# Three of eight double steps of each norm on GpSimd, and squares taken and added two blocks at a time

## The diff under test

GpSimd does the product of `branch` with the scale for the groups that begin at blocks 6, 10 and 14, in all six norms, into two SBUF buffers (`step`, `scaled`). It can't read the scale in PSUM as VectorE does, so VectorE copies it to SBUF (`swapped`) after the first add. VectorE still adds these groups to `h`. In the five norms before a product ScalarE squares two blocks in one instruction (512 columns) and GpSimd adds pairs into `pair_sums`, a sum of two halves; `stat_pre` sums both. Between the adds GpSimd does its three steps, in a fixed order.

```diff
+POOL_STEPS = (6, 10, 14)
...
+        square_pairs, pair_sums, pool_steps = (sq, source), y, (step, scaled)
...
                 pe.wait_ge(sem("square_added"), squares_pre(n) + KB)
-                sum_over_features(sum_sq[:, :], "stat_done")
+                column_sums(pair_sums[:, 0, :], True, False)
+                column_sums(pair_sums[:, 1, :], False, True).then_inc(sem("stat_done"), 1)
...
                     input_high(n, b)
-                    square(h[:, b, :], squares_pre(n) + b, b, lambda: None)
+                    if b % 2:
+                        act.wait_ge(sem("square_added"), squares_pre(n) + max(b - 3, 0))
+                        nc.scalar.activation(square_pairs[b // 2 % 2][:, :, :], h[:, b - 1:b + 1, :], ACT.Square)\
+                            .then_inc(sem("squared"), 2)
...
+            def pool_step(m, i):
+                b = POOL_STEPS[i]
+                if i == 0:
+                    pool.wait_ge(sem("scale_copied"), m + 1)
+                if i > 1:
+                    pool.wait_ge(sem("h_ready"), KB * m + POOL_STEPS[i - 2] + 2)
+                pool.wait_ge(sem("gained"), KB * m + b + 2)
+                nc.gpsimd.tensor_tensor(pool_steps[i % 2][:, :, :], branch[:, b:b + 2, :],
+                                        swapped[:, :].unsqueeze(1).to_broadcast([P, 2, TOKENS]), ALU.mult)\
+                    .then_inc(sem("pool_stepped"), 1)
+
+            def add_pairs(k0, first, last):
+                for j in range(first, last):
+                    pool.wait_ge(sem("squared"), k0 + 2 * j + 2)
+                    pool.wait_ge(sem("square_added"), k0 + 2 * j if j > 1 else k0)
+                    nc.gpsimd.tensor_tensor(pair_sums[:, :, :], square_pairs[0][:, :, :] if j == 1 else pair_sums[:, :, :],
+                                            square_pairs[j % 2][:, :, :], ALU.add)\
+                        .then_inc(sem("square_added"), 4 if j == 1 else 2)
+
+            def steps_and_squares(m, n):
+                pool_step(m, 0)
+                add_pairs(squares_pre(n), 1, 2)
+                pool_step(m, 1)
+                add_pairs(squares_pre(n), 2, 4)
+                pool_step(m, 2)
+                add_pairs(squares_pre(n), 4, 8)
...
-                add_squares(squares_pre(m + 1))
+                steps_and_squares(m, m + 1)
...
+            for i in range(len(POOL_STEPS)):
+                pool_step(NORMS - 1, i)
...
+                    if b in POOL_STEPS:
+                        k = POOL_STEPS.index(b)
+                        stepped = pool_steps[k % 2][:, :, :]
+                        if late:
+                            xs_low(n, late.pop(0))
+                        dve.wait_ge(sem("pool_stepped"), len(POOL_STEPS) * m + k + 1)
+                    else:
...
+                    if b == 0:
+                        V.tensor_copy(swapped[:, :], extra[:, 0:TOKENS]).then_inc(sem("scale_copied"), 1)
```

More of the change, by code:

```diff
@@ L1200, in _ @@
                 root(7 + 8 * l)
-                add_squares(squares_pre(4 + l))
+                steps_and_squares(3 + l, 4 + l)
                 for i in range(7):
@@ L1257, in norm @@
                 late = []
-                for i, (b, width) in enumerate(NORM_GROUPS):
+                stepped_blocks, ring = (KB - 2 * len(POOL_STEPS)) * m, 0
+                for b, width in NORM_GROUPS:
                     scale = extra[:, 0:TOKENS].unsqueeze(1).to_broadcast([P, width, TOKENS])
[L1260 to L1266, removed]
+                    stepped = score[ring % 2][:, 0:width * TOKENS].rearrange("p (a t) -> p a t", a=width)
+                    if b in POOL_STEPS:
[5 more added lines that the diff above has]
+                    else:
+                        dve.wait_ge(sem("gained"), KB * m + b + width)
+                        V.tensor_tensor(stepped, branch[:, b:b + width, :], scale, ALU.mult)\
+                            .then_inc(sem("step_ready"), width)
+                        stepped_blocks, ring = stepped_blocks + width, ring + 1
+                        if late:
+                            xs_low(n, late.pop(0))
+                        dve.wait_ge(sem("step_ready"), stepped_blocks)
                     V.tensor_tensor(h[:, b:b + width, :], h[:, b:b + width, :], stepped, ALU.add)\
                         .then_inc(sem("h_ready"), width)
+                    if b == 0:
+                        V.tensor_copy(swapped[:, :], extra[:, 0:TOKENS]).then_inc(sem("scale_copied"), 1)
                     for i in late:
```

## What the kernel has to compute

```python
hn = rmsnorm(h, norm_mix_pre[layer])
...
h = h + rmsnorm(mix, norm_mix_post[layer])
f = squared_relu_mlp(rmsnorm(h, norm_mlp_pre[layer]), w_up[layer], w_down[layer])
h = h + rmsnorm(f, norm_mlp_post[layer])
```

## The kernel as it stood

| | before |
|---|---|
| median of three runs | 3085.49 us |
| the profiled execution, its span | 3082.19 us, 3080.5 us |
| TensorE busy | 3022.8 us (98%) |
| VectorE busy | 2186.4 us (71%) |
| ScalarE busy | 1458.7 us (47%) |
| GpSimd busy | 281.1 us (9%) |

### Its profile

How to read it: one execution, slowest core, us unless ns; L and a number is a source line. 1 busy time by engine, 2 the same in 40 slices (tenths; PEclk the granted TensorE clock), 3 DMA queues, 4 the chain that set the end, 5 groups by cost and what they waited for, 6 DMA issues and landing times. The chain is left out here.

```text
span 3080.5 us, 48069 instructions
## 1 busy us (share of the span) xinstructions
PE 3022.8 (98%) x17715; PEld 2659.2 (86%) x17715; DVE 2186.4 (71%) x2921; ACT 1458.7 (47%) x1837; POOL 281.1 (9%) x191
## 2 busy tenths in 40 slices
PE   8999999999999999999999999999999999999997
PEld 7888888888888888888888888888888888888887
DVE  6777775767666687765856666676879865879764
ACT  5334544433334555545533333344656545656453
POOL 0002300000000400004100000002300004200003
PEclk9999999999999999999999999999999999999999
DMA  6555455555555444445455554555444435344444
GB/s 238 178 190 185 171 189 185 187 189 191 191 188 186 158 178 164 174 153 205 164 191 191 188 186 173 202 191 191 151 163 166 162 137 205 138 177 156 159 152 176
DMA packets 76555, 548.29 MB, mean 178 GB/s; under 512 B 8480, under 2 KB 8992, under 8 KB 10656
## 3 DMA queue, kind: packets, MB, share of 16 engines
q1 hardware_dynamic: 76448, 546.81, 49.2%
HBM read 544.68 MB, written 2.10 MB: 177 GB/s over the span
## 5 line engine op out<-in xcount | busy, mean ns | idle before, releaser
L801 ACT ACTIVATE w_high<-raw 128x2048 fp32r<-128x2048 f32 x511 | 975.0, 1908 | 1106.8 <-DMA raw<-stream 1106.1
L301 PE MATMUL acc<-xs,w_high 128*128 128x512 f32 x4947 | 1244.6, 397 | 9.7 <-ACT w_high L941 8.8
L1215 DVE TENSOR_TENSOR w_low<-raw,w_high 128x2048 fp32r<-128x2048 f32 x511 | 1164.7, 2279 | 105.2 <-ACT w_high L801 102.4
L301 PEld LDWEIGHTS acc<-xs,w_high 128*128 128x128 f32 x4947 | 911.7, 189 | 197.4 <-ACT w_high L941 8.8
L301 PE MATMUL acc<-inner,w_high 128*128 128x512 f32 x2880 | 692.3, 391 | 0.0
L308 PE MATMUL acc<-xs,w_low 128*128 128x256 f32 x4962 | 685.1, 284 | 0.0
L308 PEld LDWEIGHTS acc<-xs,w_low 128*128 128x128 f32 x4962 | 657.5, 192 | 23.3
L1224 DVE TENSOR_REDUCE y<-acc 128x256 f32<-128x512 f32 x406 | 279.4, 689 | 485.0 <-PE acc L308 479.9
L301 PEld LDWEIGHTS acc<-inner,w_high 128*128 128x128 f32 x2880 | 528.2, 188 | 101.9 <-issue 0.7
L308 PEld LDWEIGHTS acc<-inner,w_low 128*128 128x128 f32 x2976 | 382.2, 191 | 14.9
L308 PE MATMUL acc<-inner,w_low 128*128 128x256 f32 x2976 | 386.8, 283 | 0.0
(11 more groups left out here) (170 smaller groups left out, 1405.6 us busy)
## 6 DMA issues: line engine op xcount, KB each, us to landing
raw<-stream SPq DMA_DIRECT2D x514, 1024.0 KB, 4.8
h<-x_t SPq DMA_DIRECT2D x4, 512.0 KB, 7.7
out<-h SPq DMA_DIRECT2D x4, 512.0 KB, 2.7
raw<-stream SPq DMA_DIRECT2D x2, 512.0 KB, 7.0
consts<-tables SPq DMA_DIRECT2D x1, 960.0 KB, 16.3
branch<-w_spatial SPq DMA_DIRECT2D x1, 512.0 KB, 17.0
branch<-b_spatial SPq DMA_DIRECT2D x1, 512.0 KB, 17.7
prob_t<-lambdas SPq DMA_DIRECT2D x1, 256.0 KB, 17.8
```

Source lines behind the costliest of these rows:

```text
L301: nc.tensor.matmul(acc[s][:, :], w_high[:, s, kt * P:(kt + 1) * P], x[:, kt, :, :], start=(kt == first_of[0]), stop=False, skip_group_chec ...
L801: nc.scalar.activation(w_high[:, s, 0:units * P], raw[:, s, 0:units * P], ACT.Copy)\
L1215: V.tensor_tensor(w_low[:, s, 0:units * P], raw[:, s, 0:units * P], w_high[:, s, 0:units * P], ALU.subtract).then_inc(low_ready, 1)
```

## Measured

The edit cost 0.9% of the run time.

The changed kernel takes 3111.6 us (median of four runs, 3110.4 to 3114.62), the kernel before 3084.51 us beside it. The ratio is 1.009, with a 95% interval of 1.0078 to 1.0102: 27 us slower, where the forecast was 3087 us and no change within 0.2%. The execution profiled after is the longest of the four, 3114.62 us with a span of 3112.9 us.

A forecast was written before the change was run, and what follows sets the result against it. TensorE was taken to bound the five norms that feed a product, VectorE the last. Column sums 1.9 us plus waiting 1.5 less 1.7 in the last norm made about 1.7 us more: 3087 us, range 3083 to 3096.

The forecast's parts named there:

- Three double steps fewer only widen VectorE's lead: Norms feeding a product: three VectorE double steps fewer (0.69 us each) only widen its lead over TensorE; nothing gained there.
- TensorE is 2.8 us behind VectorE: Norm before the first MLP: VectorE ends its last xs block at 359.23 us, TensorE its three products at 362.00 us.
- GpSimd's nine operations of 1.6 us end just as TensorE asks: Seven adds and two steps from 347.6 us end at 362.0 us; 0.3 us waiting allowed a norm, 1.5 in five.
- The strongest way to the other side: GpSimd's line at 1.9 us each: TensorE stands 2.7 us in five norms, about 3099 us; slower by over 0.2% given 0.17.
- The column sums cost 0.37 us a norm: Before the statistic, four small matmuls on TensorE become eight: 0.37 us a norm, about 1.9 us in five norms.
- The last norm gains 1.7 us: Last norm, VectorE is the path: three products gone, 2.1 us, less about 0.4 us for the scale copy: 1.7 us gained.

## Looking back

### Why the prediction was wrong

**The main cause.** GpSimd's work is not free for VectorE. A VectorE operation that reads both inputs from SBUF, and begins while a GpSimd instruction runs, ends only after that instruction: 0.28 us after it for a low part of 256 columns (350.13 us against 349.85), 0.55 us for an add of a step of 512 columns (353.25 us against 352.70). A low part is VectorE's half of the next input `xs`, a step GpSimd's product of `branch` with the scale. With 10 GpSimd instructions of 512 columns in a norm (1.27 to 1.74 us each), the sixteen low parts took 15.0 us instead of 8.3, and the three adds of GpSimd's steps 4.2 us instead of 2.0; the three products taken away gave back 2.1 us. Counted from the spread of the scale in the norm before the first MLP, VectorE ended its low parts 7.5 us later and TensorE came to the sum of the squares 6.2 us later; the other norms before a product lost about as much, and the kernel took 27 us more. With the squares added in pairs and no step on GpSimd, where VectorE reads nothing of GpSimd's, the kernel was 14 us slower than before; with the three steps computed as well and read by nobody it was 22 us slower; with every wide GpSimd instruction cut in two, which gives GpSimd more work, it was 13 us faster than the change.

**"Three double steps fewer only widen VectorE's lead": wrong, the step that failed.** The prediction priced VectorE's operations at their durations of before. It saw that GpSimd's adds are longer beside VectorE (0.85 us), but put what GpSimd does to VectorE at nothing, and gave no reason. So VectorE's lead shrank where it was to widen. The trace of before held the warning, in the norm before the first MLP (timeline of the kernel before: start, duration):

```profile
347.06 0.48 DVE L1248 SCALAR_TENSOR_TENSOR xs<-h,col,xs 128x256 fp32r<-128x256 f32 x1
347.29 0.83 POOL L1173 TENSOR_TENSOR sum_sq<-sum_sq,sq 128x256 f32<-128x256 f32 x1
348.06 0.48 DVE L1248 SCALAR_TENSOR_TENSOR xs<-h,col,xs 128x256 fp32r<-128x256 f32 x1
348.27 0.86 POOL L1173 TENSOR_TENSOR sum_sq<-sum_sq,sq 128x256 f32<-128x256 f32 x1
...
358.21 0.74 POOL L1173 TENSOR_TENSOR sum_sq<-sum_sq,sq 128x256 f32<-128x256 f32 x1
358.36 0.88 DVE L1248 SCALAR_TENSOR_TENSOR xs<-h,col,xs 128x256 fp32r<-128x256 f32 x1
```

VectorE made one low part each 0.99 us and GpSimd one narrow add, each starting about 0.2 us after a low part began and ending as the next began: the two took turns, and GpSimd paid with 0.85 us for an add that takes 0.74 when it is not held. Where the turns broke, at 358.36 us, the low part took 0.88 us and ended 0.29 us after the add. And while VectorE splits weights (2.29 us, both inputs in SBUF) GpSimd's adds for the norm behind a branch took 2.54 us. An instruction of 512 columns (1.27 us or more) doesn't fit into a turn of 0.99 us.

The Trainium skill has the condition in "SBUF — State Buffer", section "Who interferes with whom": a VectorE instruction with two SBUF inputs contends with a GpSimd instruction that reads SBUF, and one with at most one SBUF input, outside the 2-port modes, does not. The rows agree: with one input in PSUM the add to `h` took at most 0.69 us in the change, with two in SBUF up to 1.78.

**"TensorE is 2.8 us behind VectorE": the number was right, its reading as slack wrong.** The prediction took the 2.8 us between the last low part and the sum of the squares as room to lose. TensorE's own work on that last block is 1.04 us of it. Slack is when a block is ready against when TensorE takes it. The kernel before's TensorE began the fourth block at 348.48 us, 0.94 us after its low part was done, and the last at 360.96 us, 1.73 us after. TensorE needs 1.04 us a block and VectorE 0.99 us, so the two ran almost level, and a stretch early in the norm came through: with the squares in pairs and no step on GpSimd VectorE lost 2.5 us a norm and TensorE 2.6. In the change TensorE came to the sum 1.43 us after the last low part, so of the 2.8 us only 1.3 were there to take up VectorE's 7.5.

**"GpSimd's nine operations of 1.6 us end just as TensorE asks": the size about right, the wait absent.** The wide operations took 1.27 to 1.48 us, one 1.74. The last add ended at 366.77 us and TensorE came to it at 368.48 us, late itself. The strongest way to the other side that the prediction named, TensorE waiting for GpSimd's sum, is therefore not what happened; the loss came earlier, through VectorE.

**"The column sums cost 0.37 us a norm": about right.** The next product began 0.81 us after the first of eight small matmuls, instead of 0.37 us after the first of four: 0.44 us more.

**"The last norm gains 1.7 us": right.** From the spread to the end of the span it went from 15.3 to 13.7 us, 1.6 us less. No low parts are made there, and GpSimd is idle when VectorE adds its steps, so nothing is stretched. The prediction gave neither as a reason; the same three adds cost 4.2 us in the norm before the first MLP.

What stays open: that both inputs in SBUF is the condition rests on operations of different inputs in the same traces; no run moved one input of the low part to PSUM. Nor does a run show that GpSimd couldn't have read the scale from PSUM, as the text ahead says.

### What to carry to other kernels

Before moving work from VectorE to GpSimd, look at what VectorE still does beside it: here operations with both inputs in SBUF were lengthened by each GpSimd instruction that was already at work when they began, so the moved work was paid for again, and fewer, wider GpSimd instructions lengthened them more (a low part up to 1.59 us, against 1.06 with each cut in two). This shows as a longer duration and not as a wait, so compare the minimum, median and maximum of one instruction's duration. And measure a lead block by block, when ready against when taken, before calling it slack.

### What the runs showed of the hardware

The cost of a meeting falls on both engines but unequally. A VectorE low part of 0.47 us went up to 1.59 us, while GpSimd's 512 columns went from 1.27 to 1.48 us, and once to 1.74. Two engines that hold each other up can settle into a rhythm in which neither seems to lose much, as the kernel before did with 0.99 us a turn; lengthening one side's instruction broke it. Which of the two is held goes by who begins first, but the start of a record tells it only roughly: where VectorE's record starts 0.03 us ahead of GpSimd's (348.54 and 348.57 us in the change) it was VectorE that was held, where it starts 0.09 us ahead (363.03 and 363.12 us) it was GpSimd.
